# A hybrid retention and sparse-attention layer on eight cores: residual update moved to VectorE, query scale to GpSimd, tables earlier, five more weight places

## The chip, the cores and the metric

The kernel runs on 8 cores of one Trainium2 chip. Each core computes 128 of the 1024 output rows, from its own copy of the inputs; the cores exchange nothing. The metric is the device time in microseconds (us) of the slowest core.

## The reference, cut to what matters

One decoder layer, all in float32, D = 1024, 1024 tokens:

```python
h = rms_norm(x, norm_mix_pre)
r_q, r_k, r_v, r_g, n_q, kc, vc, ks, vs, kw, vw, n_g, m_g = split(h @ w_in)
ret = silu(r_g) * group_norm_heads(retention(r_q, r_k, r_v))
nsa = nsa_attention(n_q, kc, vc, ks, vs, kw, vw, sigmoid(n_g), ...)   # 16 heads: compressed, selected, window
mix = (g_a * ret + g_b * nsa) @ w_out
x = x + rms_norm(mix, norm_mix_post)        # the mixing normalisation
h = rms_norm(x, norm_ffn_pre)
f = (silu(h @ w_u) * (h @ w_v)) @ w_ffn_out
x = x + rms_norm(f, norm_ffn_post)
x = x + sigmoid(rms(x) @ w_ple_gate) * (p @ w_ple)
```

The attention scores carry a distance term (slope of the head times the distance of query and key), which the kernel adds from tables.

## The kernel before, in words

Weights are read once, in 146 units of at most 128x1024 floats (512 KB), in one fixed order: `rk`, `rv`, `rq`, `nq` (queries), `values`, `keys`, `kw`, then the gates `rg0 rg1 ma0 ma1 mb0 mb1`, `out0`, `out1`, and for the feed-forward chunks `u0 v0 u1 v1 f00 f01 u2 v2 ...`, last `ple0 ple1 pg0 pg1`. The unit `v0.2` is the third of `v0`. Every unit passes through four hands (class `WeightStream`): SP's queue issues its DMA into a staging place (L280), as soon as the unit that lay there before has been split; ScalarE (ACT) writes the rounded high half `w_hi` (L287); VectorE (DVE) writes the rest `w_lo` (L295); TensorE (PE) multiplies high and low halves in three matmuls for each 128x128x512 product (`mm3`, L306 to L308), six for a unit. There are four pairs `w_hi`/`w_lo`, so the high half of unit n waits until PE has used unit n-4. Staging places are a ring: five at first, four more from unit `mb1.1`, six more from unit `v0.1` (`growth`, L244). SP issues strictly in order: one unit whose place is not free holds back all behind it.

The phases run one after another on each engine's in-order queue, each with its order written out by hand:

- `KeysAndValues` ends with the queries: PE turns four heads at a time into a bank, ACT writes `q_hi` head by head with the head's scale (L907), DVE writes `q_lo` head by head (L971).
- `Attention` works through eight pairs of heads. SP loads the distance tables only when the last window key is split (L1166 ff.). DVE's first step B0 adds the table to the scores (L1285), ACT takes the exponential (L1235), DVE scales the selected branch (L1293), PE turns the probabilities (L1361), ACT and DVE split them (L1247, L1298), PE multiplies by the values. After the last gate GpSimd (POOL) forms two 128x1024 products for the coming norms (L1583, L1585). The unit `out0.3` is split only once attention is over, in `Tail`.
- `Tail` starts with `out0`, `out1`, then `Norm` N1, the mixing normalisation: ACT squares both halves of the product, POOL makes mean and root (L1471, L1473), DVE makes the next input `x_pre` in three parts (L1485, L1488), PE turns them, ACT and DVE split them, PE goes on with `u0`. The residual x itself is brought up to date beside this: ACT scales y out of the banks into `ple_sig` (L1451), POOL multiplies by the gain and adds to x (L1466, L1469), ACT squares x (L1431), POOL makes the root that the first `silu` needs. Then come the feed-forward chunks, N2 (the same norm on f, which turns x itself, L1512) and the last gate.

The order of the first chunk in `Tail.scalar` is the part that the change rewrites:

```python
high(act, self.end("u0") + S.PAIRS)
self.N1.square_x(act)
...
for name in self.names(i):
    self.split(high, act, name)
    if name == "u1":
        hidden_high(0)
    if name == ("u" if i else "v") + str(i):
        silu(i)
```

## Time and profile before

| | |
|---|---|
| median of 3 runs | 523.03 us (521.46 to 523.06) |
| profiled execution | 522.59 us |
| its span, slowest core (core 4) | 520.8 us |
| spans of the eight cores | 514.3 to 520.8 us |
| busy, share of the span | PE 93%, DVE 69%, ACT 60%, POOL 12% |
| chain of waits | PE 65%, DVE 14%, DMA 8%, ACT 8%, issue 4%, POOL 1% |
| DMA | 90.84 MB, mean 174 GB/s |

The span counts from the first to the last instruction of a core; the execution's own time has 1.8 us around it. A row of the timeline gives start and duration in us, engine, line, operation, output and inputs, and in brackets the idle time before and who ended it. `x7` means seven alike, merged; the duration is then that of all.

### The profile page before, as it was taken

To read this page: it belongs to the slowest core of one execution; us is meant where nothing else is said; L and a number is where in the kernel's file an instruction comes from. 1 tells how busy PE (TensorE), PEld (TensorE's weight loads), DVE (VectorE), ACT (ScalarE), POOL (GpSimd) and SP (SyncE) were. 2 spreads that over 40 slices of the span, in tenths; PEclk is the share of its full clock that TensorE was granted. 3 is DMA by queue.
4 is the path that set the end of the run, shared out by engine and by line. 5 is a ranking of instruction groups with operands and counts; after the bars stand their busy time and mean duration, and the time that the engine had idled before them with its cause. 6 is when DMAs were issued, how large, how long until landed. Compare 5 with 4: busy or idle time off the path is not lost.

```text
span 520.8 us, 6967 instructions; the slowest of 8 cores (514.3 to 520.8 us)
## 1 busy us (share of the span) xinstructions
PE 482.3 (93%) x2543; PEld 407.4 (78%) x2543; DVE 360.5 (69%) x535; ACT 314.7 (60%) x493; POOL 64.8 (12%) x74
## 2 busy tenths in 40 slices
PE   1999999999999999998999999999796899999966
PEld 0888788898789888997778888788674688888845
DVE  2710754357653644235889999999986999999876
ACT  3671544346744400216898888888575788878664
POOL 0003000200010000003322410411402500000011
PEclk9999999999999999999999999999998999999989
DMA  7995000297992411003633235851329999999961
GB/s 200 321 323 172 1 1 1 78 295 216 285 282 77 152 40 42 0 3 89 222 121 96 68 123 176 270 212 53 110 78 292 338 336 317 311 340 340 305 250 40
DMA packets 27666, 90.84 MB, mean 174 GB/s; under 512 B 3728, under 2 KB 4368, under 8 KB 27536
## 3 DMA queue, kind: packets, MB, share of 16 engines
q1 hardware_dynamic: 27632, 90.40, 54.4%
q8 instruction: 20, 0.33, 0.3%
q14 instruction: 14, 0.11, 0.1%
HBM read 89.86 MB, written 0.52 MB: 174 GB/s over the span
## 4 chain that ended last, share of the span: by engine, by line
PE 65%; DVE 14%; DMA 8%; ACT 8%; issue 4%; POOL 1%; SPq 0%; DVEq 0%; ACTq 0%; POOLq 0%
PE ps L306 19%; PE ps L307 18%; PE ps L308 18%; DMA stage<-in_weights 8%; DVE w_lo L295 5%; ACT w_hi L287 3%; PE ps L1361 3%; DVE probs_t_lo L1298 2%; PE ps L1373 2%; DVE probs L1285 2%; PE ps L1374 2%; PE ps L1047 1%; DVE probs L1293 1%; ACT probs_t_hi L1247 1%; ACT probs L1235 1%
## 5 line engine op out<-in xcount | busy, mean ns | idle before, releaser
L295 DVE TENSOR_TENSOR w_lo<-stage,w_hi 128x1024 fp32r<-128x1024 f32 (+2 forms) x146 | 178.8, 1255 | 28.6 <-ACT w_hi L287 26.4
L287 ACT ACTIVATE w_hi<-stage 128x1024 fp32r<-128x1024 f32 (+2 forms) x146 | 149.4, 1045 | 69.2 <-PE ps L308 53.4
L306 PE MATMUL ps<-w_hi,h_hi 128*128 128x512 f32 (+2 forms) x152 | 57.1, 376 | 13.0 <-DVE w_lo L295 13.0
L307 PE MATMUL ps<-w_lo,h_hi 128*128 128x512 f32 (+2 forms) x152 | 56.1, 369 | 0.0
L308 PE MATMUL ps<-w_hi,h_lo 128*128 128x512 f32 (+2 forms) x152 | 56.0, 369 | 0.0
L306 PE MATMUL ps<-w_hi,own_t_hi 128*128 128x512 f32 x120 | 49.1, 409 | 4.2 <-DVE w_lo L295 3.3
L307 PE MATMUL ps<-w_lo,own_t_hi 128*128 128x512 f32 x120 | 47.7, 398 | 0.0
L308 PE MATMUL ps<-w_hi,own_t_lo 128*128 128x512 f32 x120 | 47.7, 397 | 0.0
L306 PEld LDWEIGHTS ps<-w_hi,h_hi 128*128 128x128 f32 x152 | 29.3, 193 | 17.7 <-DVE w_lo L295 13.8
L1247 ACT ACTIVATE probs_t_hi<-ps 128x512 fp32r<-128x512 f32 x56 | 32.4, 595 | 16.5 <-PE ps L1374 10.2
L1298 DVE TENSOR_TENSOR probs_t_lo<-ps,probs_t_hi 128x512 fp32r<-128x512 f32 x56 | 37.0, 683 | 3.5 <-ACT probs_t_hi L1247 3.3
L1361 PE MATMUL ps<-ident,probs 128*128 128x128 f32 x224 | 32.7, 274 | 5.4 <-DVE probs_t_lo L1298 4.0
L306 PE MATMUL ps<-h_hi,w_hi 128*128 128x512 f32 (+2 forms) x104 | 37.6, 362 | 0.0
L307 PE MATMUL ps<-h_lo,w_hi 128*128 128x512 f32 (+2 forms) x104 | 37.5, 360 | 0.0
L308 PE MATMUL ps<-h_hi,w_lo 128*128 128x512 f32 (+2 forms) x104 | 37.5, 360 | 0.0
L1235 ACT ACTIVATE probs<-probs,least 128x640 f32<-128x640 f32 (+2 forms) x48 | 36.8, 770 | 1.0 <-DVE least L1285 1.0
L308 PEld LDWEIGHTS ps<-w_hi,h_lo 128*128 128x128 f32 x152 | 29.1, 192 | 4.7
L1361 PEld LDWEIGHTS ps<-ident,probs 128*128 128x128 f32 x224 | 25.4, 140 | 9.0 <-issue 4.8
L306 PEld LDWEIGHTS ps<-w_hi,own_t_hi 128*128 128x128 f32 x120 | 23.0, 192 | 12.0 <-DVE w_lo L295 4.3
L307 PEld LDWEIGHTS ps<-w_lo,h_hi 128*128 128x128 f32 x152 | 29.4, 193 | 3.8
L479 DVE TENSOR_TENSOR x_split_lo<-x_rows,x_split_hi 128x512 fp32r<-128x512 f32 x14 | 9.6, 691 | 26.9 <-ACT x_split_hi L427 26.9
L308 PEld LDWEIGHTS ps<-w_hi,own_t_lo 128*128 128x128 f32 x120 | 23.1, 192 | 5.0
(222 smaller groups left out, 995.3 us busy)
## 6 DMA issues: line engine op xcount, KB each, us to landing
stage<-in_weights SPq DMA_DIRECT2D x140, 512.0 KB, 11.5
x_rows<-in_x SPq DMA_DIRECT2D x8, 512.0 KB, 14.3
x_turned<-in_x_t SPq DMA_DIRECT2D x7, 512.0 KB, 11.8
stage<-in_weights SPq DMA_DIRECT2D x4, 304.0 KB, 5.1
w1k<-in_w_k SPq DMA_DIRECT2D x1, 1152.0 KB, 8.2
stage<-in_weights SPq DMA_DIRECT2D x2, 384.0 KB, 7.5
x_turned<-in_x_t SPq DMA_DIRECT2D x2, 256.0 KB, 6.8
dmat<-in_consts SPq DMA_DIRECT2D x1, 512.0 KB, 5.3
```

The costliest lines, as they stand in the source:

```text
L287: self.nc.scalar.activation(self.hi[u % self.PAIRS][:, 0:self.U.width(u)], self.stage(u), ACT.Copy)\
L295: self.nc.vector.tensor_tensor(self.lo[u % self.PAIRS][:, 0:w], self.stage(u), self.hi[u % self.PAIRS][:, 0:w].bitcast(F32), ALU.subtract)\
L306: nc.tensor.matmul(out, a[0], b[0], start=start, stop=False)
L307: nc.tensor.matmul(out, a[0], b[1], start=False, stop=False)
L308: return nc.tensor.matmul(out, a[1], b[0], start=False, stop=stop)
L1235: m = nc.scalar.activation(e[:, hh, a:a + size], e[:, hh, a:a + size], ACT.Exp, bias=self.least[:, slot, b, hh:hh + 1], scale=-1.0, accum_ ...
L1247: nc.scalar.activation(self.t_hi[:, i % 2, :], K.ps[:, 4 + i % 2, :], ACT.Copy).then_inc(self.high, 1)
L1285: m = nc.vector.tensor_tensor_reduce(e[:, hh, a:a + size], src, d[:], SLOPE[2 * pair + hh], 3e38, ALU.add, ALU.min, self.least[:, slot, b, ...
L1298: nc.vector.tensor_tensor(self.t_lo[:, i % 2, :], K.ps[:, 4 + i % 2, :], self.t_hi[:, i % 2, :].bitcast(F32), ALU.subtract)\
L1361: m = nc.tensor.transpose(K.ps[:, 4 + i % 2, col:col + P], self.E[pair % 2][:, hh, a:a + P], K.ident[:])
L1373: nc.tensor.matmul(self.O, v, self.t_hi[:, i % 2, cols], start=(n == 0 and c == 0), stop=False)
L1374: m = nc.tensor.matmul(self.O, v, self.t_lo[:, i % 2, cols], start=False, stop=(n == NBATCH - 1 and c == 1))
```

## The change

- **Queries.** The 16 head scales become a table `qs` among the constants. POOL multiplies all queries by it in one 128x1536 operation, behind its memsets early in `KeysAndValues`; PE waits for it before it turns queries. ACT and DVE split a whole bank (96x512) at once: 4 operations each for 16.
- **Tables.** SP issues the three distance tables once the first product of the key compression is done. For this `kw` moves to another place.
- **Places.** The ring grows three times instead of twice: four places from `mb1.1`, two from `out1.3` (in the gates RG and MA, free when POOL's fourth product `gained` is made), nine from `v0.3`: 20 places in all for 15.
- **POOL** forms the two products for the norms only after DVE's last scaling L1293 (`c_sel`).
- **Norm.** POOL adds EPS to the first half's mean ahead of time, DVE adds the second half (128x1), POOL makes the root. For N1, the residual update is four DVE operations of 128x512 in two pairs (`update`), placed behind the splits `w_lo` of `u1.0` and of `u1.2`; ACT's two copies and POOL's four operations go. In ACT's order `square_x` moves behind `w_hi` of `u1.3`, `silu(0)` behind that of `v1.2`; PE turns the first hidden chunk behind `v1.1`.
- Many semaphores are shared between uses, with their counts shifted (`AFTER_X`, `thirds`), which moves no instruction.

```diff
-        self.growth = [(U.at["ma1"] + ahead, [h + at for at in (0, 8, 16, 24)]),
-                       (U.at["out0"] + ahead + 4, [h + at for at in (4, 12, 20, 28)] + [z, z + 4])]
+        self.growth = [(U.at["ma1"] + ahead, [h + at for at in (0, 8, 16, 24)]),
+                       (U.at["out0"] + ahead - 2, [x + 19.75, x + 23.75]),
+                       (U.at["out0"] + ahead + 6, [h + at for at in (40, 4, 12, 20, 28)] + [z, z + 4, x + 27.75, x + 14.75])]
...
-        self.kw = K.place("kw", [DK, NG, WKEYS], F32, x)
+        self.kw = K.place("kw", [DK, NG, WKEYS], F32, x + 12.75)
...
+        pool.wait_ge(K.nq_out, len(QUERIES))
+        nq = K.nq[:].rearrange("p (h d) -> p h d", h=NH)
+        nc.gpsimd.tensor_tensor(nq, nq, K.const("qs").unsqueeze(2).to_broadcast([P, NH, DK]), ALU.mult).then_inc(self.q_scaled, 1)
...
-                for j in range(self.HPB):
-                    i = self.HPB * b + j
-                    nc.scalar.activation(K.q_hi[:, i, :], self.q_bank(b)[:, j * P:(j + 1) * P], ACT.Copy, scale=QSCALE[i])\
-                        .then_inc(self.q_high, 1)
+                heads = slice(self.HPB * b, self.HPB * (b + 1))
+                nc.scalar.activation(flat(K.q_hi[:, heads, :]), self.q_bank(b), ACT.Copy).then_inc(self.q_high, 1)
...
+        pe.wait_ge(self.q_scaled, 1)
...
-        sp.wait_ge(K.kv_mapped, 2)
-        sp.wait_ge(K.kw_low, 2 * NG)
+        sp.wait_ge(K.cmp_hidden, 1)
         for name, dst, done in (("dwin", self.dwin, self.d_win), ("dcmp", self.dcmp, self.d_win), ("dsel", self.dsel, self.d_sel)):
...
+        sp.wait_ge(K.kv_mapped, 2)
+        sp.wait_ge(K.kw_low, 2 * NG)
         sp.dma_start(K.gn_row[:], self.A["ret_gn_g"][0].partition_broadcast(P)).then_inc(self.gn_landed, 16)
 
-        for (u, _), pairs in zip(S.growth, (PAIRS // NG, PAIRS)):
-            S.load(sp, u)
-            sp.wait_ge(self.s_win, 2 * pairs)
-            sp.wait_ge(self.s_sel, 2 * pairs)
-            if pairs < PAIRS:
-                K.tail_loads(sp)
+        (after_keys, _), (after_gates, _), (after_scores, _) = S.growth
+        S.load(sp, after_keys)
+        sp.wait_ge(self.s_win, 2 * (PAIRS // NG))
+        sp.wait_ge(self.s_sel, 2 * (PAIRS // NG))
+        K.tail_loads(sp)
+        S.load(sp, after_gates)
+        sp.wait_ge(self.gained, 4)
+        S.load(sp, after_scores)
+        sp.wait_ge(self.turned, self.nth(PAIRS - 1, 0))
+        S.load(sp, after_scores + 1)
+        sp.wait_ge(self.s_win, NH)
+        sp.wait_ge(self.s_sel, NH)
+        S.load(sp, after_scores + 5)
         sp.wait_ge(S.used, units_of(S, GATES[-1])[1])
+        S.load(sp, after_scores + 7)
+        sp.wait_ge(self.sig_turned, 1)
+        sp.wait_ge(self.ret_turned, 1)
...
+        pool.wait_ge(self.c_sel, NH)
         K.tail_products(pool)
...
+    def update(self, dve, half):
+
+        nc, cols = self.K.nc, halves[half]
+        dve.wait_ge(self.summed, len(self.PARTS))
+        nc.vector.scalar_tensor_tensor(out=self.y[:, cols], in0=self.K.ps[:, self.banks[half], :], scalar=self.rstd[:, 0:1],
+                                       in1=self.post[:, cols], op0=ALU.mult, op1=ALU.mult).then_inc(self.gained, 1)
+        dve.wait_ge(self.gained, half + 1)
+        nc.vector.tensor_tensor(self.x[:, cols], self.x[:, cols], self.y[:, cols], ALU.add).then_inc(self.added, 1)
...
-        dve.wait_ge(self.rstd_made, 1)
+        dve.wait_ge(self.first_eps, self.nth + 1)
+        dve.wait_ge(self.squared, self.thirds + 2)
+        nc.vector.tensor_scalar(self.ss[:, 1:2], self.ss[:, 1:2], self.ss[:, 3:4], None, ALU.add).then_inc(self.y_mean, 1)
+        dve.wait_ge(self.y_rstd, self.nth + 1)
...
-        self.N1.square_x(act)
...
+                    after = {"u1": {0: lambda: self.N1.square_x(act), 3: lambda: silu(0)}, "v1": {1: lambda: hidden_high(0)}}
+                    self.split(high, act, name, after.get(name, {}))
+                    if i and name == f"u{i}":
                         silu(i)
...
+                    after = {"v0": {1: lambda: self.N1.update(dve, 0), 3: lambda: self.N1.update(dve, 1)},
+                             "u1": {3: lambda: hidden(0)}, "v1": {1: lambda: hidden_low(0)}}
+                    self.split(low, dve, name, after.get(name, {}))
```

**SP, the weights around the end of attention.** In the order before, the rows run from `out0.3` (the first, on `stage_56`) to `v0.2`; `stage_55` to `stage_59` are the first five places, 60 to 63 the next four.

```order
L280 DMA stage_56<-in_weights 128x1024
L280 DMA stage_57<-in_weights 128x1024
L280 DMA stage_58<-in_weights 128x1024
L280 DMA stage_60<-in_weights 128x1024
L280 DMA stage_61<-in_weights 128x1024
L280 DMA stage_62<-in_weights 128x1024
L280 DMA stage_63<-in_weights 128x1024
L280 DMA stage_59<-in_weights 128x1024
L280 DMA stage_55<-in_weights 128x1024
L280 DMA stage_56<-in_weights 128x1024
L280 DMA stage_64<-in_weights 128x1024
L280 DMA stage_65<-in_weights 128x1024
L280 DMA stage_66<-in_weights 128x1024
```

In the order after, from `out1.2` to `u1.0`; 64 and 65 are the two places in the gates, and 66 is the first of the nine:

```order
L284 DMA stage_60<-in_weights 128x1024
L284 DMA stage_64<-in_weights 128x1024
L284 DMA stage_65<-in_weights 128x1024
L284 DMA stage_61<-in_weights 128x1024
L284 DMA stage_62<-in_weights 128x1024
L284 DMA stage_63<-in_weights 128x1024
L284 DMA stage_59<-in_weights 128x1024
L284 DMA stage_55<-in_weights 128x1024
L284 DMA stage_56<-in_weights 128x1024
L284 DMA stage_66<-in_weights 128x1024
L284 DMA stage_67<-in_weights 128x1024
```

Before, the second row on 56 is `v0.0`, nine units behind `out0.3` on the same place; after, the two places 64 and 65 come in between, `v0.0` and `v0.1` take 59 and 55, and the unit on the place of `out0.3` is `v0.2`.

**DVE, behind the third part of N1** (`own_t_lo` 128x512), before:

```order
L1493 TENSOR_TENSOR own_t_lo<-ps,own_t_hi 128x512
L295 TENSOR_TENSOR w_lo_76<-stage_56,w_hi_72 128x1024
L295 TENSOR_TENSOR w_lo_77<-stage_64,w_hi_73 128x1024
L295 TENSOR_TENSOR w_lo_74<-stage_65,w_hi_70 128x1024
L295 TENSOR_TENSOR w_lo_75<-stage_66,w_hi_71 128x1024
L295 TENSOR_TENSOR w_lo_76<-stage_67,w_hi_72 128x1024
L295 TENSOR_TENSOR w_lo_77<-stage_68,w_hi_73 128x1024
L295 TENSOR_TENSOR w_lo_74<-stage_69,w_hi_70 128x1024
L1672 SCALAR_TENSOR_TENSOR ffn_hidden<-ps,n_mix_rstd,ffn_gate 128x512
```

and after:

```order
L1523 TENSOR_TENSOR own_t_lo<-ps,own_t_hi 128x512
L299 TENSOR_TENSOR w_lo_81<-stage_59,w_hi_77 128x1024
L299 TENSOR_TENSOR w_lo_82<-stage_55,w_hi_78 128x1024
L299 TENSOR_TENSOR w_lo_79<-stage_56,w_hi_75 128x1024
L299 TENSOR_TENSOR w_lo_80<-stage_66,w_hi_76 128x1024
L299 TENSOR_TENSOR w_lo_81<-stage_67,w_hi_77 128x1024
L1500 SCALAR_TENSOR_TENSOR y<-ps,n_mix_rstd,row_mix_post 128x512
L1503 TENSOR_TENSOR x_own<-x_own,y 128x512
L299 TENSOR_TENSOR w_lo_82<-stage_68,w_hi_78 128x1024
L299 TENSOR_TENSOR w_lo_79<-stage_69,w_hi_75 128x1024
L1500 SCALAR_TENSOR_TENSOR y<-ps,n_mix_rstd,row_mix_post 128x512
L1503 TENSOR_TENSOR x_own<-x_own,y 128x512
```

Each pair `y`, `x_own` is one half of the residual update; `ffn_hidden` now stands four splits behind the second.

**ACT, from the splits of `v0` on**, before:

```order
L1447 ACTIVATE own_t_hi<-ps 128x512
L1451 ACTIVATE ple_sig<-ps,n_mix_rstd 128x512 x2
L287 ACTIVATE w_hi_72<-stage_56 128x1024
L287 ACTIVATE w_hi_73<-stage_64 128x1024
L287 ACTIVATE w_hi_70<-stage_65 128x1024
L287 ACTIVATE w_hi_71<-stage_66 128x1024
L1431 ACTIVATE squares,n_mix_ss<-x_own 128x1024
L287 ACTIVATE w_hi_72<-stage_67 128x1024
L287 ACTIVATE w_hi_73<-stage_68 128x1024
L287 ACTIVATE w_hi_70<-stage_69 128x1024
L1619 ACT_TABLE_LOAD
L1619 ACTIVATE ffn_gate<-ps,n_mix_rstd 128x512
```

and after:

```order
L291 ACTIVATE w_hi_77<-stage_67 128x1024
L291 ACTIVATE w_hi_78<-stage_68 128x1024
L291 ACTIVATE w_hi_75<-stage_69 128x1024
L291 ACTIVATE w_hi_76<-stage_70 128x1024
L1462 ACTIVATE squares,n_mix_ss<-x_own 128x1024
L291 ACTIVATE w_hi_77<-stage_71 128x1024
L291 ACTIVATE w_hi_78<-stage_72 128x1024
L291 ACTIVATE w_hi_75<-stage_73 128x1024
L1654 ACT_TABLE_LOAD
L1654 ACTIVATE ffn_gate<-ps,n_mix_rstd 128x512 x2
```

The copies `ple_sig` are gone, and `squares` of x stands after the eighth split behind N1 instead of the fourth, ahead of that of `v1.0`.

## Rows read from the trace of the kernel before

**Rows 1.** Spans and granted TensorE clock of two cores.

```profile
core 1: 514.3 us, clock 0.996
...
core 4: 520.8 us, clock 0.992
```

**Rows 2.** Busy time in two stretches, core 4: span, engines, clock, DMA share, GB/s.

```profile
395.36:405.00 9.64, 8.68 (x32) 6.09 (x32) 6.88 (x9) 5.69 (x9) 3.59 (x3) 0.82 0.98 305
418.60:484.00 65.40, 65.40 (x299) 54.15 (x298) 60.98 (x57) 53.18 (x56) 0.00 (x0) 1.00 1.01 329
```

**Rows 3.** Table issue with us to landing, then timeline (start, us) of SP, DVE, ACT.

```profile
d_cmp<-in_consts SPq DMA_DIRECT2D x1, 32.0 KB, 4.6
...
241.07 0.42 SPq L1169 DMA_DIRECT2D d_cmp<-in_consts  x1
...
243.34 1.67 DVE L971 SCALAR_TENSOR_TENSOR nq_split_lo<-ps,nq_split_hi 96x128 fp32r<-96x128 f32 x8 [0.37 <-ACT nq_split_hi L907]
245.85 0.82 DVE L1285 CUSTOM_DVE_ANT_0 probs<-ps,d_win 128x640 f32<-128x640 f32 x1 [0.84 <-issue]
...
242.52 1.43 ACT L907 ACTIVATE nq_split_hi<-ps 96x128 fp32r<-96x128 f32 x8
...
245.86 1.28 ACT L1235 ACT_TABLE_LOAD   x1
```

**Rows 4.** Line L1293 (ns min/median/max), then timeline of DVE and POOL.

```profile
L1293 DVE TENSOR_SCALAR probs<-probs,inv_total,branch_gate x16: 811/814/2315, 255.9 to 371.7; 128x1024 f32<-128x1024 f32 x16
...
368.07 2.31 DVE L1293 TENSOR_SCALAR probs<-probs,inv_total,branch_gate 128x1024 f32<-128x1024 f32 x1
...
371.69 1.47 DVE L1293 TENSOR_SCALAR probs<-probs,inv_total,branch_gate 128x1024 f32<-128x1024 f32 x1
...
367.48 2.36 POOL L1583 TENSOR_TENSOR x_pre<-x_own,row_ffn_pre 128x1024 f32<-128x1024 f32 x1
```

**Rows 5.** Timeline of POOL and DVE where the mixing norm starts.

```profile
392.65 0.96 POOL L1471 TENSOR_SCALAR n_mix_ss<-n_mix_ss 128x1 f32<-128x1 f32 x1 [20.04 <-ACT squares L1431]
...
393.10 0.42 DVE L1661 TENSOR_TENSOR p_split_lo<-p_in,p_split_hi 128x256 fp32r<-128x256 f32 x1
```

**Rows 6.** Timeline of DVE, ACT and PE behind the mixing norm.

```profile
396.59 0.74 DVE L1485 SCALAR_TENSOR_TENSOR y<-ps,n_mix_rstd,row_ffn_pre 128x512 f32<-128x512 f32 x1
397.36 0.69 DVE L1488 TENSOR_TENSOR x_pre<-x_pre,y 128x512 f32<-128x512 f32 x1
...
402.81 11.31 DVE L295 TENSOR_TENSOR w_lo<-stage,w_hi 128x1024 fp32r<-128x1024 f32 x7 [1.41 <-ACT w_hi L287]
...
415.47 4.63 DVE L295 TENSOR_TENSOR w_lo<-stage,w_hi 128x1024 fp32r<-128x1024 f32 x4
...
408.49 1.06 ACT L1431 ACTIVATE squares<-x_own 128x1024 f32<-128x1024 f32 x1 [2.87 <-POOL x_own L1469]
...
405.13 0.50 PE L306 MATMUL ps<-w_hi,own_t_hi 128*128 128x512 f32 x1 [0.67 <-DVE w_lo L295]
```

**Rows 7.** Chain of waits inside the feed-forward stage: start, us, what.

```profile
430.22 0.23 PE ps L306
...
430.90 0.23 PE ps L306
```

**Rows 8.** Timeline of SP's queue: weight issues around the end of attention.

```profile
362.30 4.96 SPq L280 DMA_DIRECT2D stage<-in_weights  x3
...
384.75 3.52 SPq L280 DMA_DIRECT2D stage<-in_weights  x5
```

**Rows 9.** Core 4 waits and PE, then the same places on core 1.

```profile
ACT w_hi L287 <- DMA stage<-in_weights: 3.8, 7, 1.2
...
499.56 0.44 PE L1512 MATMUL ps<-ident,x_own 128*128 128x128 f32 x2 [1.65 <-DVE x_own L1488]
...
368.69 1.47 DVE L1293 TENSOR_SCALAR probs<-probs,inv_total,branch_gate 128x1024 f32<-128x1024 f32 x1
...
495.24 0.44 PE L1512 MATMUL ps<-ident,x_own 128*128 128x128 f32 x2 [0.69 <-DVE x_own L1488]
```

More of the change, by code:

```diff
@@ L109 @@
 UW = 1024
+AFTER_X = 16
 class Units:
@@ L315, in units_of, with project_own @@
     return a, starts[starts.index(a) + 1]
-def project_own(K, pe, name, out, x_hi, x_lo, last=NK - 1, norm=None):
+def project_own(K, pe, name, out, x_hi, x_lo, last=NK - 1, norm=None, after={}):
     S = K.S
@@ L363, in __init__ @@
         self.ss, self.square_inv = (K.place(n, [P, NT], F32, z + 40 + i / 32) for i, n in enumerate(("ss", "mean_inv")))
-        self.t_landed = [sem(f"x_turned_landed{k}") for k in range(NK + 1)]
+        then = ["dmat", "cmp", "d_win", "d_sel", "gn", "tail", "out", "", ""]
+        K.t_landed = self.t_landed = [sem(f"x_turned{k}_landed_then_{then[k]}") for k in range(NK + 1)]
         self.x_landed = K.S.landed[K.S.STAGES:K.S.STAGES + NT]
@@ L967, in vector @@
             for b in range(2 * g, 2 * g + 2):
-                dve.wait_ge(self.q_high, self.HPB * (b + 1))
-                for j in range(self.HPB):
-                    i = self.HPB * b + j
-                    nc.vector.scalar_tensor_tensor(out=K.q_lo[:, i, :], in0=self.q_bank(b)[:, j * P:(j + 1) * P], scalar=QSCALE[i],
-                                                   in1=K.q_hi[:, i, :].bitcast(F32), op0=ALU.mult, op1=ALU.subtract)\
-                        .then_inc(self.q_low, 1)
+                dve.wait_ge(self.q_high, b + 1)
+                heads = slice(self.HPB * b, self.HPB * (b + 1))
+                nc.vector.tensor_tensor(flat(K.q_lo[:, heads, :]), self.q_bank(b), flat(K.q_hi[:, heads, :]).bitcast(F32), ALU.subtract)\
+                    .then_inc(self.q_low, 1)
             if g == 0:
@@ L1445, in scalar @@
             part, turned = self.turned_part(n)
-            act.wait_ge(self.turned, n + 1)
+            act.wait_ge(self.turned, self.thirds + n + 1)
             nc.scalar.activation(flat(K.t_hi[:, part, :]), turned, ACT.Copy).then_inc(self.high, 1)
-        if self.next_x is not None:
-            act.wait_ge(self.scaled, len(self.PARTS))
-            for half in range(2):
-                nc.scalar.activation(self.y_scaled[:, halves[half]], K.ps[:, self.banks[half], :], ACT.Copy, scale=self.rstd[:, 0:1])\
-                    .then_inc(self.y_out, 1)
     def square_x(self, act):
-        act.wait_ge(*((self.summed, len(self.PARTS)) if self.next_x is None else (self.added, 2)))
-        act.wait_ge(self.squared, 2)
+        act.wait_ge(*((self.summed, self.thirds + len(self.PARTS)) if self.next_x is None else (self.added, 2)))
+        act.wait_ge(self.squared, self.thirds + 2)
         self.squares(self.spare[:], self.x[:], 2).then_inc(self.squared, 1)
@@ L1460, in gpsimd @@
         nc, K = self.K.nc, self.K
-        for n, (c, more) in enumerate(((1, self.ss[:, 0:1]), (2, 0.0))):
-            if n and self.next_x is not None:
-                for half in range(2):
-                    cols = halves[half]
-                    pool.wait_ge(self.y_out, half + 1)
-                    nc.gpsimd.tensor_tensor(self.y_scaled[:, cols], self.y_scaled[:, cols], self.post[:, cols], ALU.mult)\
-                        .then_inc(self.y_gained, 1)
-                    pool.wait_ge(self.y_gained, half + 1)
-                    nc.gpsimd.tensor_tensor(self.x[:, cols], self.x[:, cols], self.y_scaled[:, cols], ALU.add).then_inc(self.added, 1)
-            pool.wait_ge(self.squared, c + 1)
-            nc.gpsimd.tensor_scalar(self.ss[:, c:c + 1], self.ss[:, c:c + 1], more, EPS, ALU.add, ALU.add).then_inc(self.mean, 1)
-            pool.wait_ge(self.mean, n + 1)
-            nc.gpsimd.tensor_tensor(self.rstd[:, n:n + 1], self.ss[:, c:c + 1], K.power[:, 0:1], ALU.pow).then_inc(self.rstd_made, 1)
+        pool.wait_ge(self.squared, self.thirds + 1)
+        nc.gpsimd.tensor_scalar(self.ss[:, 3:4], self.ss[:, 0:1], EPS, None, ALU.add).then_inc(self.first_eps, 1)
+        pool.wait_ge(self.y_mean, self.nth + 1)
+        nc.gpsimd.tensor_tensor(self.rstd[:, 0:1], self.ss[:, 1:2], K.power[:, 0:1], ALU.pow).then_inc(self.y_rstd, 1)
+        pool.wait_ge(self.squared, self.thirds + 3)
+        nc.gpsimd.tensor_scalar(self.ss[:, 2:3], self.ss[:, 2:3], EPS, None, ALU.add).then_inc(self.mean, 1)
+        pool.wait_ge(self.mean, self.nth + 1)
+        nc.gpsimd.tensor_tensor(self.rstd[:, 1:2], self.ss[:, 2:3], K.power[:, 0:1], ALU.pow).then_inc(self.x_rstd, 1)
+    def update(self, dve, half):
[5 more added lines that the diff above has]
+        nc.vector.tensor_tensor(self.x[:, cols], self.x[:, cols], self.y[:, cols], ALU.add).then_inc(self.added, 1)
     def vector(self, dve, meanwhile):
@@ L1513, in tensor @@
             m.then_inc(self.turned, 1)
-        pe.wait_ge(self.low, 1 + sum(tiles[0] >= part.stop for part in self.PARTS))
+        pe.wait_ge(self.low, self.thirds + 1 + sum(tiles[0] >= part.stop for part in self.PARTS))
 class Tail:
@@ L1563, in names, with split @@
         return [f"u{i}", f"v{i}"] if i < WHOLE else [f"u{i}"]
-    def split(self, split, engine, name):
+    def split(self, split, engine, name, after={}):
         a, b = units_of(self.K.S, name)
```

95 lines of the change are left out of this document (51 added, 44 removed).

## The prediction

> **What bounds the kernel now.** I began with the spans and clocks of the cores. The eight spans fall in two groups, and the time is set by the longer one: core 4 takes 520.8 us, core 1, of the shorter group, 514.3 us, and core 4 has the lower mean clock [rows 1]. Then the busy times by stretch. In the feed-forward stage, 418.6 to 484, PE is busy without a gap and DMA's share is 1.01 at the same time [rows 2]: PE sets the pace there, and the weight stream only just keeps up. A half unit, three matmuls, takes 430.90 - 430.22 = 0.68 us in the chain of waits [rows 7], so a unit takes PE 1.36 us; its transfer takes 0.524 MB / 329 GB/s = 1.59 us [rows 2]. A stream that is slower than its user lives on its lead, and the lead runs out towards the end. What is to be won therefore lies in PE's gaps at four places, which I looked up in the timelines: the start of attention, its end, the mixing norm, and the last stage.
>
> **The start of attention (tables, queries).** B0, DVE's first step on scores, starts at 245.85, though DVE was through with the queries at 243.34 + 1.67 = 245.01. The small table was issued at 241.07 and took 4.6 us to land, until 245.67: B0 waited for it [rows 3]. With the tables issued behind the first compression product, some 20 us sooner, that wait is gone. What is late next are the queries. Four `q_lo` of 96x512 in place of sixteen of 96x128: nothing in the rows has this form; the nearest is the 128x512 operation of two inputs, 0.69 us [rows 6], hence 1.3 us for two against 1.67 us for eight [rows 3]. ACT saves about as much, 1.43 us for eight [rows 3] against an estimated 1.1 for two. By hand: ACT begins the third bank at 242.5 less 0.2, DVE ends the fourth at 244.3, B0 starts there, 1.5 us sooner. ACT is through with the queries 0.4 to 0.7 us sooner, which moves its table load of 1.28 us at 245.86 [rows 3] and the first exponential. The second exponential waits for DVE, about 1.3 us sooner. Bounds 0.4 (ACT alone) and 1.7 us; I take **-1.3**, since DVE carries the rounds that follow. POOL's 128x1536 multiplication comes some 80 us before it is needed: 2.36 us for 1024 columns [rows 4] give 3.5 us, while DVE and POOL have nothing urgent. At nothing; uncovered it would be 3.5 us.
>
> **The end of attention (POOL's products).** DVE's scaling L1293 takes 0.81 us in the median, but 2.31 and 1.47 us in the last pair, exactly while POOL forms its two products from 367.48 on [rows 4]. DVE is the engine everything waits for there. With the products behind both scalings, 2.31 + 1.47 - 2 x 0.814 = 2.15 us go: **-2.1**. Below: 1.5, if the first split behind is then held by ACT. Above: 2.3. The products now lie beside DVE's splits out of PSUM and end at about 376.5; they are needed at 393. The Trainium skill, page "SBUF — State Buffer", section "Who interferes with whom", says that DVE and GpSimd share one port pair as an exclusive lock, that a `tensor_scalar` can need it, and a two-input operation only if both inputs lie in SBUF. The long 2.31 us agrees with a full wait behind POOL. By that rule the operations with a PSUM input go free and the gain stands, but `own_t_lo`, both of whose inputs are in SBUF, could be held if POOL runs late; that is a rival below.
>
> **The mixing norm.** POOL's addition of 0.96 us from 392.65 to 393.61 goes [rows 5]. But DVE does the new addition in its own order, and is in `p_split_lo` until 393.52 [rows 5]: the sum comes at about 393.7, as before. **0**, bounds -0.1 and +0.2.
>
> **The residual update.** Seven splits behind the norm take 11.31 us, 1.62 us each, beside POOL's work; four later ones 4.63 us, 1.16 us each [rows 6]. So POOL costs DVE 7 x 0.46 = 3.2 us. PE's stall of 0.67 us at 405.13 [rows 6] is one of four, some 3 us in sum up to the third unit of `v1`. The change takes this away and gives DVE 2 x (0.74 + 0.69) = 2.9 us [rows 6]: nearly the same. Worse, the order chains them. By hand, with high halves at PE's pace, DVE has split `u1.0` at 408.0, does the first update, ends `u1.2` at 411.75 and the second update at 413.15. It then splits `u1.3`, 0.5 us late for PE. ACT's `squares` of 1.06 us [rows 6] waits for 413.15 and ends at 414.3; only then comes `w_hi` of `v1.0`, whose matmuls start 0.95 us late. `silu(0)`, behind three more high halves and a table load, is done at 419.4 and `ffn_hidden` at 420.2, 0.85 us late for PE's turn. With two small ones this is 3.1 us of stalls for 3.1 before, and 0.3 more at the next chunk: **+0.4**. Bounds: -3.1 (no stall left) and +2.9 (the update wholly on the path).
>
> **Five more places.** SP issues three units at 362.3 to 367.3 and nothing until 384.75 [rows 8]: `v0.0` needs the place of `out0.3`, which is split only when attention is over. The nine new places lie behind it in the queue. After the change the unit that is stuck there is `v0.2`, so of five new places only two give lead: 2 x 1.59 = 3.2 us. ACT waits for weights seven times, 3.8 us in all, late in the stage, and PE stands 1.65 us before it turns x [rows 9]. The price can be read from core 1, where ACT waits for no weight in this stage: from its last scaling at 368.69 to its end are 145.6 us, on core 4 from 371.69 520.8 - 371.69 = 149.1 us [rows 1, 9]. PE's gap before the turn is 0.69 us there [rows 9]. Part of the 3.5 us is the clock: the granted clock is 0.82 behind a long gap [rows 2], and core 1's mean is higher [rows 1]. A lead of 3.2 us covers waits that add up to 3.8 us but hold the end back by less than 2; I take **-3.5**, bounds 0 and -3.8.
>
> **Sum.** -1.3 - 2.1 + 0 + 0.4 - 3.5 = -6.5 us on the profiled execution's own time of 522.59 us, which is 516.1; the median of the runs shown is 0.44 us above that execution, so I forecast **516.5 us**.
>
> **Rivals.** (1) The lead is worth nothing, because the two cores of a pair draw on one supply and core 4 simply streams slower: the last term is 0, and the time 520.0. For it: core 1 has the same program and no wait. Against: the queue issues nothing for 17 us on core 4 [rows 8], and a lead can be built in that time whatever the supply. Chance 0.12. (2) The first chunk runs free: DVE is quick enough, the stalls go, and the term is -3.1 in place of +0.4: 513.0. For it: 11.31 against 4.63 us. Against: `squares` behind the second update. Chance 0.15. (3) The early tables or the shifted products do not do what they say: B0 stays bound by ACT (-0.4), or POOL's late products hold `own_t_lo` and the first split of `out1` and give back 2.1 us. Times 517.4 and 518.6. By the port rule of the Trainium skill's "SBUF — State Buffer" the second of these can happen only if POOL is late. Chance 0.09. (4) Slower: PE's stalls around `silu(0)`, 0.95 and 0.85 us by hand, grow together to a gap like the 1.65 us of [rows 9], and the clock falls to its lower level, 1.2 of 2.4 GHz. A unit then takes twice 1.36 us, so each unit at that level adds 1.36 us to the forecast of 516.5. It decides from 6.5 / 1.36, about five units at that level; eight give 516.5 + 8 x 1.36, or 527.4. Against: the stretch at 0.82 lasts under 10 us now. Chance 0.03. The rest, 0.61, is the forecast.
>
> **Range and chances.** The likeliest case with its bounds spans 514.5 to 518.5; reaching to most of the first three rivals gives 512.8 to 520.2. A measurement of this kernel can tell 0.3%, 1.6 us, from no change; 521.46 is the border. Faster 0.92; the same 0.05 (rival 1 with another term short); slower 0.03.
>
> **What would show it.** Right: B0 at about 244.3, all L1293 at 0.81 us, five issues instead of three before SP's pause, no ACT wait for weights, a gap of some 0.7 us before the last turn. The first chunk would show a stall before `v1.0` and one before the first `ffn_hidden` is turned. Wrong: weights still late in the last stage, or no stalls in the first chunk.

## The result, and the profile after

| | before | after |
|---|---|---|
| median of 6 runs | 523.04 us (521.46 to 523.47) | 517.79 us (516.34 to 518.46) |
| ratio, 95% interval | | 0.9906 (0.9887 to 0.9924) |
| profiled execution, its span | 522.59, 520.8 us | 517.74, 516.0 us |

The kernel became 5.3 us faster; the forecast was 516.5 us, the range 512.8 to 520.2. In four experiments below (`tables_late`, `split_later`, the two together, `products_early`) cores of a die ran at a mean clock near 0.95 from the feed-forward stage on; their whole times say nothing, and only steps ahead of it, up to the turn of N1, are read.

The cores now lie close together, where before they fell in two groups [rows 1]:

```profile
core 0: 514.9 us, clock 0.993
core 1: 514.5 us, clock 0.993
core 2: 514.1 us, clock 0.995
core 3: 515.6 us, clock 0.993
core 4: 516.0 us, clock 0.993
core 5: 514.0 us, clock 0.993
core 6: 512.8 us, clock 0.995
core 7: 514.7 us, clock 0.993
```

**A clock of the kernel's own.** Cores reach attention at different times, because the inputs and weights of the early phases come at different speed (in the kernel before, ACT waits 11.7 us for weights ahead of that point on core 4 and 6.4 us on core 1): DVE's first step on the window keys (L957 before, L967 after) starts between 233 and 239 us in the profiles here. Counted from that step, the stages up to the first turn of N1 repeat on all eight cores to about 0.1 us where nothing waits for a transfer. So small terms can be read from a profile though the whole time scatters by 2 us. The kernel after, core 4:

```profile
238.94 0.89 DVE L967 TENSOR_TENSOR kw<-ps,rstd_row 96x320 f32<-96x320 f32 x2 [5.88 <-PE ps L312]
...
243.67 0.68 DVE L980 TENSOR_TENSOR nq_split_lo<-ps,nq_split_hi 96x512 fp32r<-96x512 f32 x1
244.27 0.81 DVE L1307 CUSTOM_DVE_ANT_0 probs<-ps,d_win 128x640 f32<-128x640 f32 x1
...
245.44 2.89 DVE L299 TENSOR_TENSOR w_lo<-stage,w_hi 128x1024 fp32r<-128x1024 f32 x1 [0.21 <-ACT w_hi L291]
248.25 0.81 DVE L1307 CUSTOM_DVE_ANT_0 probs<-ps,d_win 128x640 f32<-128x640 f32 x1
...
242.48 4.76 POOL L860 TENSOR_TENSOR ks_split_lo<-ks,ks_split_hi 96x1024 fp32r<-96x1024 f32 x2 [83.02 <-ACT ks_split_hi L919]
```

B0 starts at 244.27, as forecast. But the weight split behind it takes 2.89 us: it starts beside POOL's split of the keys, which ends at 242.48 + 4.76 = 247.24, and ends 1.1 us after that, which is close to the 1.22 us of an ordinary split. The second window step B1 stands behind it. The start and the end of attention, all in us:

| core 4, from the step on the window keys | before | after | difference |
|---|---|---|---|
| B0 starts | 7.14 | 5.33 | -1.81 |
| B1 starts | 9.69 | 9.31 | -0.38 |
| last scaling ends | 134.45 | 132.06 | -2.39 |
| from there to the first turn of N1 | 22.20 | 22.72 | +0.52 |
| from there to the first turn of N2 | 104.20 | 103.26 | -0.94 |
| from there to the end | 21.24 | 19.02 | -2.22 |

With the step itself 0.23 us later, which lies ahead of everything that the change touches but for POOL's multiplication and the earlier issue of the tables, the last four rows sum up to -4.8 us, the difference of the spans.

The end of attention on core 4, DVE, then ACT and POOL:

```profile
367.87 0.81 DVE L1315 TENSOR_SCALAR probs<-probs,inv_total,branch_gate 128x1024 f32<-128x1024 f32 x1
368.80 1.29 DVE L1320 TENSOR_TENSOR probs_t_lo<-ps,probs_t_hi 128x512 fp32r<-128x512 f32 x2
...
370.19 0.81 DVE L1315 TENSOR_SCALAR probs<-probs,inv_total,branch_gate 128x1024 f32<-128x1024 f32 x1
371.47 0.69 DVE L1320 TENSOR_TENSOR probs_t_lo<-ps,probs_t_hi 128x512 fp32r<-128x512 f32 x1 [0.46 <-ACT probs_t_hi L1269]
372.07 0.68 DVE L1335 TENSOR_TENSOR nsa_t<-nsa_t,ps 128x512 f32<-128x512 f32 x1
...
370.83 0.60 ACT L1269 ACTIVATE probs_t_hi<-ps 128x512 fp32r<-128x512 f32 x1 [1.59 <-PE ps L1396]
...
371.09 2.37 POOL L1619 TENSOR_TENSOR x_pre<-x_own,row_ffn_pre 128x1024 f32<-128x1024 f32 x1 [3.79 <-DVE probs L1315]
```

Both scalings are back at 0.81 us, and then DVE waits 0.46 us for ACT: that is the 0.5 us given back. POOL's product lies beside `nsa_t` (0.68 us, one input in PSUM) and costs it nothing.

The first chunk and the last turn on core 4, PE, DVE and ACT:

```profile
413.62 0.50 PE L310 MATMUL ps<-w_hi,own_t_hi 128*128 128x512 f32 x1 [0.50 <-DVE w_lo L299]
415.87 0.50 PE L310 MATMUL ps<-w_hi,own_t_hi 128*128 128x512 f32 x1 [0.60 <-DVE w_lo L299]
419.36 0.66 PE L1758 MATMUL ps<-ident,ffn_hidden 128*128 128x128 f32 x4 [0.48 <-DVE ffn_hidden L1706]
496.98 0.44 PE L1545 MATMUL ps<-ident,x_own 128*128 128x128 f32 x2 [0.66 <-DVE x_own L1518]
...
411.73 0.69 DVE L1503 TENSOR_TENSOR x_own<-x_own,y 128x512 f32<-128x512 f32 x1
412.34 1.22 DVE L299 TENSOR_TENSOR w_lo<-stage,w_hi 128x1024 fp32r<-128x1024 f32 x1
414.59 1.23 DVE L299 TENSOR_TENSOR w_lo<-stage,w_hi 128x1024 fp32r<-128x1024 f32 x1 [1.03 <-ACT w_hi L291]
...
412.46 1.06 ACT L1462 ACTIVATE squares<-x_own 128x1024 f32<-128x1024 f32 x1 [2.26 <-DVE x_own L1503]
```

The stalls that the prediction named stand before `u1.3`, before `v1.0` and before the hidden chunk is turned. ACT waits for no weight behind attention on any of the eight cores; before, five cores waited there, core 2 for 5.9 us in all and core 4 for 3.8 us [rows 9]. The gap before the last turn, 1.65 us [rows 9], is 0.66.

The gap had a price beyond its own length. The 9.64 us from the last turn on, core 4 before and then core 4 after; the third number from the end is the granted clock:

```profile
499.56:509.20 9.64, 7.22 (x26) 5.25 (x27) 7.25 (x11) 5.14 (x9) 2.08 (x2) 0.82 0.39 160
```

```profile
496.98:506.62 9.64, 8.13 (x36) 5.90 (x36) 9.48 (x13) 6.04 (x10) 2.20 (x2) 1.00 0.24 96
```

Before, three cores (2, 4 and 7, with gaps of 1.65, 1.65 and 1.37 us) were granted 0.65 to 0.82 there and took 21.1 to 21.6 us from the turn to their end; the other five were granted 1.00 and took 19.0 to 20.0 us, core 0 with a gap of 1.63 us among them. After, all eight were granted 1.00 and took 18.9 to 19.2 us. The 0.18 of 9.64 us that core 4 was not granted are 1.7 us of full clock, so most of the 2.22 us in the last row of the table is the clock.

SP's queue around the end of attention:

```profile
329.88 19.60 SPq L284 DMA_DIRECT2D stage<-in_weights  x7
...
362.11 4.96 SPq L284 DMA_DIRECT2D stage<-in_weights  x3
383.14 0.80 SPq L284 DMA_DIRECT2D stage<-in_weights  x2
```

The pause from 367 on is still there [rows 8], behind three issues as before. The two extra units went out sooner: seven issues from 330 to 350, where before there were five.

### The profile page after: what moved, and what is told of

It reads as the page before. It is cut to its first block, busy times and chain, and to the rows that moved or that the text cites. A ratio compares the mean times of both kernels' runs of the same rounds, so it can differ in the third digit from the quotient of the medians.

```text
span 516.0 us, 6943 instructions; the slowest of 8 cores (512.8 to 516.0 us)
## 1 busy us (share of the span) xinstructions
PE 481.5 (93%) x2543; PEld 407.0 (79%) x2543; DVE 358.7 (70%) x529; ACT 313.4 (61%) x479; POOL 57.7 (11%) x71
## 4 chain that ended last, share of the span: by engine, by line
PE 73%; DVE 13%; ACT 8%; issue 3%; DMA 1%; POOL 1%; SPq 0%; DVEq 0%; ACTq 0%; POOLq 0%
PE ps L310 21%; PE ps L311 21%; PE ps L312 21%; DVE w_lo L299 4%; PE ps L1383 3%; ACT w_hi L291 2%; DVE probs_t_lo L1320 2%; PE ps L1395 2%; PE ps L1396 2%; DVE probs L1307 2%; PE ps L1055 1%; DMA x_turned<-in_x_t 1%; ACT probs_t_hi L1269 1%; ACT probs L1257 1%; DVE kz L513 1%
```

## The experiments

All are timed beside the kernel before. Its median there was 519.9 us (the kernels with other places, and `update_on_pool`) and 520.9 us (`lead_only`, `queries_by_head`, `update_in_gap`, `both`), against 523.0 in the comparison above. Its runs scatter from 518.0 to 524.4 us in one series, so ratios are compared, not times. The changed kernel itself was not timed in these series; where its 517.8 us stands in an expectation, it is that of the comparison above.

**15 places, as before (`p15`)**, the loop of before around SP's loads again:

```diff
-                       (U.at["out0"] + ahead - 2, [x + 19.75, x + 23.75]),
-                       (U.at["out0"] + ahead + 6, [h + at for at in (40, 4, 12, 20, 28)] + [z, z + 4, x + 27.75, x + 14.75])]
+                       (U.at["out0"] + ahead + 4, [h + at for at in (4, 12, 20, 28)] + [z, z + 4])]
```

> The changed kernel with the places of before (15, grown twice). Theory (the lead is worth the tail term): SP stops at v0.0 again, ACT waits for weights late in the feed-forward stage on the slow cores (3.8 us there before), PE stands some 1.65 us before the last turn instead of 0.66, and the time is 2 to 3.5 us above the changed kernel's 517.8, so 519.8 to 521.3. Rival (the lead is worth nothing, the slow cores stream slower for another reason): no more than 0.5 us, 517.3 to 518.3, and the gap before the last turn stays at 0.66 on all eight cores.

Measured 517.62 us, ratio 0.9953 (0.9933 to 0.9974). Four cores waited for weights, 0.2 to 1.5 us each, and one gap before the last turn was 1.22 us, the other seven 0.66 to 0.70. The theory's 519.8 to 521.3 us was missed, and the time is the rival's. The waits do come back, but here they are small.

**17 places: the two in the gates alone (`p17`)**:

```diff
-                       (U.at["out0"] + ahead + 6, [h + at for at in (40, 4, 12, 20, 28)] + [z, z + 4, x + 27.75, x + 14.75])]
+                       (U.at["out0"] + ahead + 6, [h + at for at in (4, 12, 20, 28)] + [z, z + 4])]
```

> The changed kernel with only the two places in the gates added (17 in all; the last growth has the six places of before). Theory (only units issued before SP stops at v0.2 give lead): the same as the changed kernel, 517.3 to 518.3, gap before the last turn 0.66 on all cores. Rival (all five places count, each for 1.59 us of stream): three fifths of the tail gain are gone, 519 to 520, and some cores wait for weights again.

Measured 517.29 us, ratio 0.9934 (0.9904 to 0.9965). No core waited for a weight behind attention, and all eight gaps before the last turn are 0.66 us: in the waits, two places do what five do. The interval overlaps that of `p15`, so by time the lead is not told from nothing in this series.

**18 places: the late ones without the two in the gates (`p18`)**:

```diff
-                       (U.at["out0"] + ahead - 2, [x + 19.75, x + 23.75]),
-                       (U.at["out0"] + ahead + 6, [h + at for at in (40, 4, 12, 20, 28)] + [z, z + 4, x + 27.75, x + 14.75])]
+                       (U.at["out0"] + ahead + 4, [h + at for at in (40, 4, 12, 20, 28)] + [z, z + 4, x + 27.75, x + 14.75])]
```

> The changed kernel with the nine late places but without the two in the gates (18 in all). Theory (places behind the unit that is stuck give no lead, since the stream is at its full rate from then on anyway): like the kernel with 15 places, 519.8 to 521.3, with waits for weights and a gap of 1.65 us before the last turn on the slow cores. Rival (the number of places counts): close to the changed kernel, 517.5 to 518.8.

Measured 518.54 us, ratio 0.9971 (0.9944 to 0.9998); this lies in the rival's range and below the theory's, and the interval overlaps that of `p17`, so the time decides nothing. The rows speak for the theory: cores 2 and 5 wait for weights, where none did in `p17`. Core 5, the slowest at 518.2 us, waits eleven times, and PE stands long before the last turn:

```profile
ACT w_hi L290 <- DMA stage<-in_weights: 6.3, 11, 1.7
```

```profile
498.66 0.44 PE L1542 MATMUL ps<-ident,x_own 128*128 128x128 f32 x2 [1.53 <-DVE x_own L1515]
```

More places than `p17`, and yet waits: a place behind the unit that is stuck gives no lead.

**The lead alone (`lead_only`)**: the changed kernel with the places of `p17`, and with the edits of `queries_by_head`, `tables_late`, `products_early` and `update_on_pool` (all below).

> The kernel before with little else than the two gate places (made from the changed kernel: 17 places; queries head by head, tables late, products early and the residual update on ACT and POOL again; the mean of the norm stays with DVE). Theory (the lead takes away only the waits for weights of slow cores, and of before's own path nothing): no core waits for weights in the last stage, from the step on the window keys the last scaling ends at 134.4 us as before, and the time is 0.5 to 3 us below the kernel before, by how slow its slowest core happens to be. Rival (the lead is the whole of the change): the same time as the changed kernel, 5 us below before.

Measured 519.55 us against 520.93, ratio 0.9967 (0.9950 to 0.9984). No core waits for weights behind attention. The last scaling ends at 134.38 to 134.46 us from the window keys on seven cores (134.82 on core 2, whose table came late), as before, and N1 is turned 22.16 to 22.20 us behind it, as before, with the new mean: the mean is worth 0. So the lead is worth some 1.7 us of the slowest core's time here, 0.8 to 2.6 by the interval.

**The residual update on ACT and POOL again (`update_on_pool`)**, with the order of the first chunk as before; of the edit:

```diff
+        if self.next_x is not None:
+            act.wait_ge(self.scaled, len(self.PARTS))
+            for half in range(2):
+                nc.scalar.activation(self.y_scaled[:, halves[half]], K.ps[:, self.banks[half], :], ACT.Copy, scale=self.rstd[:, 0:1])\
+                    .then_inc(self.y_out, 1)
...
-                    after = {"v0": {1: lambda: self.N1.update(dve, 0), 3: lambda: self.N1.update(dve, 1)},
-                             "u1": {3: lambda: hidden(0)}, "v1": {1: lambda: hidden_low(0)}}
-                    self.split(low, dve, name, after.get(name, {}))
+                    self.split(low, dve, name)
```

> The changed kernel with the residual update on ACT and POOL and the order of the first chunk as before (two ple_sig copies, four POOL operations, squares of x before w_hi of u1.0). Theory (this part was a draw): the stalls before u1.0 to u1.2, 0.67, 0.58 and 0.57 us, come back, those of the changed kernel (0.50, 0.60, 0.48) go, and the time is within 0.5 us of 517.8. Rival (POOL's work beside DVE cost 3.2 us of splits that PE felt): 1.5 to 3 us slower, 519.3 to 520.8.

Measured 516.89 us, ratio 0.9941 (0.9919 to 0.9964). The old stalls are back on core 4:

```profile
403.32 0.50 PE L310 MATMUL ps<-w_hi,own_t_hi 128*128 128x512 f32 x1 [0.67 <-DVE w_lo L299]
405.56 0.50 PE L310 MATMUL ps<-w_hi,own_t_hi 128*128 128x512 f32 x1 [0.58 <-DVE w_lo L299]
407.79 0.50 PE L310 MATMUL ps<-w_hi,own_t_hi 128*128 128x512 f32 x1 [0.57 <-DVE w_lo L299]
```

From the turn of N1 to that of N2 its cores take 102.7 to 103.3 us, those of the changed kernel 102.5 to 103.6. In the same series `p17`, with the new update and 17 places, took 517.29 us, and the intervals overlap: a draw. The 3.2 us by which POOL lengthens DVE's splits are hardly felt by PE.

**Tables as late as before (`tables_late`)**:

```diff
-        sp.wait_ge(K.cmp_hidden, 1)
+        sp.wait_ge(K.kv_mapped, 2)
+        sp.wait_ge(K.kw_low, 2 * NG)
         for name, dst, done in (("dwin", self.dwin, self.d_win), ("dcmp", self.dcmp, self.d_win), ("dsel", self.dsel, self.d_sel)):
...
-        sp.wait_ge(K.kv_mapped, 2)
-        sp.wait_ge(K.kw_low, 2 * NG)
```

> The changed kernel with the three distance tables issued as late as before (behind the window keys). Measured from DVE's first step on the window keys, which all cores of a profile repeat to 0.03 us, the changed kernel starts B0 at 5.34, B1 at 9.31 and ends the last scaling at 132.04 us. Theory (B0 was not the step that held attention; DVE's weight split behind it waits for POOL's split of the keys anyway): B0 0.5 to 1.9 us later, B1 and the last scaling where they are (within 0.1), time within 0.5 us of the changed kernel. Rival (the tables are worth their 0.8 us or more): B1 and the last scaling later by 0.8 us or more.

On four cores the table came in time and nothing moved. On the others B0 started at 6.59, 6.91, 7.09 and 7.37 us, and the last scaling ended at 131.98, 132.19, 132.36 and 132.62 against 132.03. Core 5, the latest:

```profile
243.66 0.82 DVE L1306 CUSTOM_DVE_ANT_0 probs<-ps,d_win 128x640 f32<-128x640 f32 x1 [1.95 <-DMA d_cmp<-in_consts]
...
244.55 1.22 DVE L299 TENSOR_TENSOR w_lo<-stage,w_hi 128x1024 fp32r<-128x1024 f32 x1
246.20 0.82 DVE L1306 CUSTOM_DVE_ANT_0 probs<-ps,d_win 128x640 f32<-128x640 f32 x1 [0.43 <-PE ps L312]
```

A table 2.03 us late costs 0.58 us at the end, since the split behind it then takes 1.22 us and not 2.89. The expected 0.1 us was kept by five cores, the four and the one with B0 at 6.59. So the theory holds up to a lateness of some 1.3 us; beyond that part of it is felt.

**The weight split behind B1 (`split_later`)**:

```diff
-DVE_FIRST = "B0 w0 B1 B2 w1 B3".split()
+DVE_FIRST = "B0 B1 w0 B2 w1 B3".split()
```

> The changed kernel with DVE's first weight split of attention put behind B1 instead of behind B0. Theory (that split takes 2.88 us for 1.23 because POOL splits the keys at the same time, and B1 stands behind it): the split falls to 1.2 to 1.6 us, B1 starts at 7.2 to 7.8 instead of 9.31 us, and the last scaling ends 0.5 to 1.6 us sooner than 132.04. Rival (the long split has another cause, or the rounds are held by ACT or PE): the split stays above 2.5 us, or B1 moves and the last scaling stays within 0.2 us.

On every core the split takes 1.22 us, B1 starts at 7.87, just above what was expected, and the last scaling ends at 130.65 us: 1.39 us sooner. Core 7, DVE and POOL:

```profile
240.06 0.81 DVE L1307 CUSTOM_DVE_ANT_0 probs<-ps,d_win 128x640 f32<-128x640 f32 x1
...
242.60 0.82 DVE L1307 CUSTOM_DVE_ANT_0 probs<-ps,d_win 128x640 f32<-128x640 f32 x1 [1.57 <-PE ps L312]
...
243.49 1.22 DVE L299 TENSOR_TENSOR w_lo<-stage,w_hi 128x1024 fp32r<-128x1024 f32 x1
...
238.27 4.78 POOL L860 TENSOR_TENSOR ks_split_lo<-ks,ks_split_hi 96x1024 fp32r<-96x1024 f32 x2 [83.04 <-ACT ks_split_hi L919]
```

**Both (`tables_late_split_later`)**, the two diffs together.

> Both of the others: tables late and the split behind B1. Theory (with the POOL wait gone from the path, B0 leads the rounds and the late table is felt): B1 and the last scaling 0.8 to 1.9 us later than in the kernel with the split moved alone, at least on the cores where B0 waited for the table. Rival (late tables are absorbed in any case): the last scaling ends where it does with the split moved alone, within 0.2 us.

Where B0 was late by 0.50, 1.53, 2.00 and 2.10 us (cores 7, 1, 2, 4), the last scaling was late by 0.48, 1.48, 1.93 and 2.06 us against the kernel with the split moved alone; the other four cores did not move. Once DVE no longer waits for POOL, a late table is felt in full.

**Queries head by head (`queries_by_head`)**, both engines as before and POOL's multiplication gone; of the edit:

```diff
-                nc.scalar.activation(flat(K.q_hi[:, heads, :]), self.q_bank(b), ACT.Copy).then_inc(self.q_high, 1)
+                for j in range(self.HPB):
+                    i = self.HPB * b + j
+                    nc.scalar.activation(K.q_hi[:, i, :], self.q_bank(b)[:, j * P:(j + 1) * P], ACT.Copy, scale=QSCALE[i])\
+                        .then_inc(self.q_high, 1)
```

> The changed kernel with the queries split head by head, 16 operations on ACT and on DVE, and no multiplication on POOL. From the step on the window keys: theory (0.43 us of the start come from ACT's shorter queries, which let POOL split the keys sooner) B1 at 9.66 instead of 9.31 and the last scaling at 132.4 to 132.5 instead of 132.04. Rival (the 0.43 us come from the tables): B1 at 9.31 and the last scaling at 132.04, with B0 alone later.

B1 at 9.65 to 9.67, the last scaling at 132.43 to 132.49 on all cores: the 0.43 us at the start are the queries' alone. Time 517.41 us, ratio 0.9933 (0.9912 to 0.9954).

**Products early (`products_early`)**:

```diff
-        pool.wait_ge(self.c_sel, NH)
         K.tail_products(pool)
```

> The changed kernel with POOL's two products for the norms not held back to the last scaling. Theory: the last two scalings take 2.31 and 1.47 us again instead of 0.81 and 0.81, the last scaling ends 2.0 us later, the turn of x_pre comes 1.5 us later (0.5 us of it is taken back by a shorter wait for ACT behind it), and the time is 1.5 us above the changed kernel. Rival (POOL does not hold DVE; the long scalings came from somewhere else): both stay at 0.81 us and the time too.

The last scalings take 2.3 and 1.5 us on all cores, the last one ends at 134.00 instead of 132.04, and N1 is turned 22.16 us behind it instead of 22.72: 1.4 us later in all. Core 2, DVE and POOL:

```profile
365.91 2.33 DVE L1314 TENSOR_SCALAR probs<-probs,inv_total,branch_gate 128x1024 f32<-128x1024 f32 x1
...
369.54 1.48 DVE L1314 TENSOR_SCALAR probs<-probs,inv_total,branch_gate 128x1024 f32<-128x1024 f32 x1
...
365.33 2.36 POOL L1618 TENSOR_TENSOR x_pre<-x_own,row_ffn_pre 128x1024 f32<-128x1024 f32 x1
367.77 2.70 POOL L1620 TENSOR_TENSOR row_ffn_pre<-row_ffn_pre,row_mix_post 128x1024 f32<-128x1024 f32 x1
```

**The update in DVE's gap (`update_in_gap`)**:

```diff
-        self.N1.vector(dve, lambda: low(dve, self.end("out1") + S.PAIRS))
+        def meanwhile():
+            low(dve, self.end("out1") + S.PAIRS)
+            self.N1.update(dve, 0)
+        self.N1.vector(dve, meanwhile)
...
-                    after = {"v0": {1: lambda: self.N1.update(dve, 0), 3: lambda: self.N1.update(dve, 1)},
+                    after = {"v0": {1: lambda: self.N1.update(dve, 1)},
...
-                    after = {"u1": {0: lambda: self.N1.square_x(act), 3: lambda: silu(0)}, "v1": {1: lambda: hidden_high(0)}}
+                    after = {"v0": {3: lambda: self.N1.square_x(act)}, "u1": {3: lambda: silu(0)}, "v1": {1: lambda: hidden_high(0)}}
```

> The changed kernel with the first residual update in DVE's idle stretch of 1.65 us before the third part of the norm, the second behind w_lo of u1.0, and ACT's squares of x three splits sooner. Theory (the stalls of the first chunk, 0.50, 0.60 and 0.48 us, come from ACT, which waits for the second update): the first two go, and from the first product of the feed-forward to the last turn it takes 100.5 to 101 us instead of 101.65. Rival (PE is held there by the splits' own rate or by the weight stream): 101.5 or more, the stalls move to later units.

Measured 515.43 us, ratio 0.9897 (0.9872 to 0.9922). From the first product of the feed-forward to the last turn the cores take 99.1 to 99.6 us instead of 101.1 to 102.3: 2.3 us less in the median core, where 0.7 to 1.2 were expected. Some of this is the mix of clocks in the two executions: between cores that were granted the same clock behind N1 it is 1.9 us (at 0.82) and 2.2 us (near 0.70). That is still more than the 1.6 us that the stalls add up to; on the slowest core all three are gone, and where the rest comes from is not shown. Core 6, DVE and ACT:

```profile
396.64 0.74 DVE L1500 SCALAR_TENSOR_TENSOR y<-ps,n_mix_rstd,row_mix_post 128x512 f32<-128x512 f32 x1
397.42 0.69 DVE L1503 TENSOR_TENSOR x_own<-x_own,y 128x512 f32<-128x512 f32 x1
398.37 0.69 DVE L1523 TENSOR_TENSOR own_t_lo<-ps,own_t_hi 128x512 fp32r<-128x512 f32 x1 [0.26 <-ACT own_t_hi L1478]
...
407.40 1.06 ACT L1462 ACTIVATE squares<-x_own 128x1024 f32<-128x1024 f32 x1
```

**Both improvements (`both`)**, the diffs of `split_later` and `update_in_gap` together.

> The changed kernel with DVE's first weight split of attention behind B1 and with the update in the gap. Theory: the 1.39 us of the first (last scaling at 130.65) and what the second gives on its own (0 to 1.1) add up, time 1.4 to 2.5 us below the changed kernel, 515.3 to 516.4 on a chip where that takes 517.8. Rival (the weight stream, at its full rate from the end of attention on, takes back what is won ahead of it): waits for weights in the last stage, and less than 1 us gained.

Measured 515.50 us, ratio 0.9883 (0.9858 to 0.9908). The attention part is 1.39 us shorter on all cores, and five of them end at 507.9 to 509.7 us. But cores 1, 5 and 7 end at 512.7, 513.7 and 512.7 us, and these wait for weights again: core 1 for 2.2 us, core 5 twice for 1.3 us in all, core 7 for 0.2 us (it is late from the early phases on; its step on the window keys comes 4.5 us after that of core 3). Cores 1 and 5 were granted 0.82 behind the last turn, as core 4 was before, and took 20.6 and 21.6 us from there to the end, where the others took 18.9 to 19.0: core 5 lost twice what it waited. The time alone fits the theory's 515.3 to 516.4, as `update_in_gap` alone had brought more than the theory gave it; but it is no shorter than that of `update_in_gap`, so the 1.39 us do not show in it, and the waits are those that the rival named. Core 5, PE:

```profile
494.71 0.79 PE L310 MATMUL ps<-w_hi,own_t_hi 128*128 128x512 f32 x1 [1.36 <-DVE own_t_lo L1523]
500.91 0.47 PE L310 MATMUL ps<-w_hi,own_t_hi 128*128 128x512 f32 x1 [1.27 <-DVE w_lo L299]
```

## Why the prediction was right, and where its steps were not

| term | forecast | measured |
|---|---|---|
| start of attention | -1.3 (-1.7 to -0.4) | -0.43 |
| end of attention | -2.1 (-2.3 to -1.5) | -1.4 to -1.5 |
| mean of the norm | 0 | 0 |
| residual update | +0.4 (-3.1 to +2.9) | 0, within 0.4 |
| five places | -3.5 (-3.8 to 0) | -3.2 on core 4, with the update in it; -1.7 in `lead_only`; not told from 0 by time in `p17` against `p15` |

**The start** was sized too large. B0 came when it was said to; the step that failed is "I take -1.3, since DVE carries the rounds that follow". What follows B0 on DVE is a weight split with both inputs in SBUF, and it waits for POOL's split of the keys. When POOL ends is set by ACT, whose queries became 0.35 us shorter: B1 moved by that, and the rest by 0.43 us. The prediction looked for POOL's hold at the end of attention and not at its start, though the trace before has it there: the same split took 2.57 us on the cores whose tables came in time. On core 4 the late table lay inside that wait; `tables_late` and `tables_late_split_later` show both sides. The Trainium skill, page "SBUF — State Buffer", section "Who interferes with whom", says that a DVE instruction with two SBUF inputs contends with a GpSimd instruction that reads SBUF; by that rule the split waits, and the traces agree (2.89 us beside POOL, 1.22 us behind it).

**The end** came out at its own lower bound or 0.1 us short of it, and for the reason given with it: DVE waits 0.46 us for ACT behind the second scaling. Taking the bound for the value would have been right, as the next waiter could be read from the rows. `products_early` shows the cause: with the wait gone the long scalings are back, and 1.4 us with them. POOL's products held nothing in their new place.

**The residual update** was a draw, as forecast. The stalls came at the places named, but with 0.50, 0.60 and 0.48 us for 0.5, 0.95 and 0.85, and the two small ones stayed away: 1.6 us of stalls where 3.1 were forecast. The prediction also had too many before: four stalls and some 3 us, where the trace has three (0.67, 0.58, 0.57) and 1.8 us. Both errors are of nearly one size and cancel in the difference, which is luck. Whether the 0.2 us less of stalls is in the stage can't be told; the scatter of the clock behind N1 (below) is larger. Rival 3 had the start at -0.4 us and the time at 517.4, nearer to the measured one than the forecast, but with B0 held by ACT, and B0 was not held; its late products did not come. Rival 4, a fall of the clock around `silu(0)`, did not happen: the granted clock is 1.00 from 412 to 432 us on core 4. Rival 2, the first chunk running free, did not happen. `update_in_gap` shows that some 2 us of its 3.5 were there to be had, with the first update in a gap that DVE had all along.

**The places** did what was said: two of the five give lead (`p17` against `p18`), the waits are gone, and the slow cores, not the others, gained. Three things were off. The two units go out from 330 us on, so behind 362 there are still three issues before SP's pause, and not the five named as a sign. The clock that the price contains is the one behind the last turn (0.82 for 1.00, above), not the one behind the mixing norm, where core 4 was granted 0.69 after and 0.82 before; that alone cost it some 0.8 us, so at one clock the row would be nearer -4.0 than -3.2 us, above the bound. And the term was read from one core of one execution: how slow the slowest core of before is differs by chip and run. Alone, the lead gave 0.33% where before took 520.9 us. Rival 1, that the lead is worth nothing, falls there, as the interval of `lead_only` ends below 1; between `p15` and `p17` it could not be excluded by time.

**The sum** fell inside the range, at -4.8 us for -6.5 on the profiled execution, since the start and the end together were 1.5 us too hopeful. That it came so near is in part luck with the size of the lead: `p17`, the same kernel with 17 places, gained 0.66% or 3.4 us where before took 519.9, about half of what was forecast. The early stream, 0.2 us later on core 4, belongs to no term.

## What to carry to other kernels

Before a wait is costed, look at what stands behind it on the same engine: a late table was free, because the next operation waited for another engine anyway. Count small terms from a step of the kernel's own that lies behind the last transfer, on all cores, and leave the total time for terms that only slow cores show. Staging places give lead only as far as the queue can fill them before it gets stuck, so count the units issued before the pause, not the places; and a faster path ahead of a saturated stream uses up that lead (`both`). A wait for weights late in the kernel can cost more than its length, as the clock may fall behind it, and did on five of the cores shown here (2, 4 and 7 before, 1 and 5 in `both`).
